# One block for the whole program, and half of the output projection's operands made under the last attention item

## The chip, the cores and the metric

The kernel runs on the 8 cores of one Trainium2 chip: two dies, cores 0 to 3 and cores 4 to 7. All cores run the same program on their own share of the data and don't talk to each other. The metric is the device time of one execution, taken from the slowest core, in microseconds (us). The five engines of a core each run their own list of instructions in order: TensorE (PE, with its weight loads PEld), VectorE (DVE), ScalarE (ACT), GpSimd (POOL) and SyncE (SP), which only issues transfers here. They wait for each other through semaphores: an instruction adds to one, and `wait_ge` holds an engine until it has reached a value.

## The reference

One decoder layer on 2048 prompt rows and 8 samples of 4 rows each, with a paged latent cache:

```python
h = rms_norm(x, norm_pre);  z = h @ w_in                      # 1024 -> 2208 columns
c_q, c_kv, k_r, u_pool, u_conv, gate = split(z)
q = rms_norm(c_q, q_norm) @ w_uq                              # 8 heads, 64 + 32 rotary
c_kv = rms_norm(c_kv, kv_norm);  k_r = rope(k_r)              # both are outputs too
q_abs = einsum(q_nope, w_uk)
s = (q_abs . c_kv + rope(q_rope) . k_r) * scale;  p = softmax(causal s);  o_lat = p . c_kv
o_att = einsum('blhr,rhd->blhd', o_lat, w_uv)                 # 512 columns
y_pool = (trailing means of u_pool over 2, 4, 8, 16 rows - u_pool) @ pool_w * pool_scale   # 256 columns
y_conv = silu(layer_norm(depthwise_conv31(glu(u_conv)))) @ conv_pw                         # 256 columns
mixed = concat(o_att, y_pool, y_conv) * silu(gate)            # 1024 columns
out = x + rms_norm(mixed @ w_out, norm_post)
```

## The kernel before

Each core makes the latents and rotary keys of all 2048 rows for itself, and owns 4 strips of 64 prompt rows and one sample of 4 rows: 260 columns. Everything is float32; where a product is to be exact it is made in three passes, of a high part (a copy rounded by ACT) and a low part (the rest, by DVE): hi·hi, lo·hi, hi·lo. So each slab of 128 columns of `w_in` or `w_out` (512 KB, loaded by SP into one of the four places of `ring`) is split by `split_slab` (lines 646 to 656): ACT writes the high part (line 656), DVE the low one (line 651), into one of three places. The order in each engine's list is fixed by lists of steps written out by hand, the same for all engines.

**Stage 1** (`stage1`, lines 117 to 643; its own `nc.Block`, line 234): for each of 17 tiles ("places") of rows, `tile` makes the products (lines 387 to 391); step COPY, ADD and Z give the row's columns and their squares; every four tiles (a quad) have a tail: E1, E2 (line 639, DVE), the powers and `rope` on POOL (lines 312 to 330), `normal_latents` (line 583), `three_keys` (line 505, ACT, which also waits until the keys of the quad before have been stored), `turn_latents` on PE (lines 434 and 438: 438 turns the keys that line 505 wrote), STORE (lines 265 and 266, SP) and E6 (lines 490, 492, 590, 593). Behind tile 16 come step OWN (PE: squares of the own rows and two query products; ACT and DVE: the splits of slabs 2, 3 and 4, lines 546 and 627), step POOL (one product) and step CONV (one product, line 663). SP loads slabs 0 to 3 at tiles 8 to 11, the query weights (1.4 MB, line 255) behind tile 16, and slabs 4 and 5 at OWN (line 244). SP's last instruction waits for all stores (line 302). Then the block ends: every engine waits for every other.

**Stage 1b and stage 2** share a second `nc.Block` (line 1723); each engine's list of stage 2 follows that of stage 1b. Stage 1b (`extras`, lines 759 to 774) starts with the turned row of root factors (`rows`, line 877), which ACT copies (line 955) and DVE multiplies in, then the remaining slab products, the queries, the decode attention (`dl`, `dk`, `ds`, `dn`, `dm`, ...) and the gates `g`. `dm` on PE (line 915) waits for the maxima that DVE makes (line 1081). DVE's first instruction there is `same` (line 1013), a sum over the unit matrix used only by the decode attention.

**Stage 2** is the prompt attention: 8 items of a strip and four heads. Item i has T (the first turns of the probabilities), R (the denominators, line 1336, which wait for DVE's line 1461), and V in two halves: values (line 1322) and turns (line 1310), the copies between them by ACT (line 1385) and DVE (line 1437). S is the scores of a later pair. DVE also runs the 62 taps of the convolution (`run_taps`, lines 706 and 710); the last 4 are in V(5,1). Small work of the other branches is put behind some halves by `filler_at` (line 1179): MEAN waits for all taps, and VAR, VROWS, PW use one PSUM bank `MB` in turn, each waiting until the one before it was read (`misc`).

**Stage 3** (`stage3`, lines 1527 to 1677, its own `nc.Block`, line 1558, behind the end of the second): four pairs of heads go through `w_uv` (line 1578), DVE gates them (line 1635), ACT and DVE make the high and low parts of the 8 blocks of `mixed` (lines 1610 and 1631), and PE makes 8 products of 24 matmuls (line 1589), the first of which waits block by block for its operand (`BLOCKS`, line 1553). Then come the squares, the norm, the addition of x (`xres`, loaded at line 1561) and the stores.

## Time and profile before

| what | us |
| --- | --- |
| median of 3 runs | 304.78 (303.58 to 304.94) |
| the profiled execution's own time | 302.94 |
| its span, slowest core (core 6) | 301.4 |
| spans of cores 0, 2, 6, 4 | 300.8, 301.1, 301.4, 299.6 |
| spans of cores 1, 3, 5, 7 | 294.7, 296.4, 295.0, 294.7 |
| busy, core 6: PE, DVE, ACT, POOL | 274.4, 197.3, 143.5, 63.5 |

The span runs from the first to the last instruction of a core; the execution's own time holds it and 1.5 us around it. Times in the text are from the start of the core's span. A clock of 1.0 is TensorE's upper level (2.4 GHz), 0.5 the lower one (1.2 GHz).

### The profile page before, as it was taken

What the parts mean: (1) busy time and instruction counts of PE and PEld (TensorE: products, weight loads), DVE (VectorE), ACT (ScalarE), POOL (GpSimd) and SP (SyncE); (2) the same over time, 40 slices, a digit from 0 to 9 for tenths busy, and PEclk for the clock granted to TensorE, in tenths of its full rate; (3) what the DMA queues carried; (4) which work ended last, traced back from release to release, by engine and by line L of the source; (5) the groups of instructions that cost most, each with busy time, mean ns of one, the idle gap of its engine ahead of it and who ended that gap; (6) DMA issues with size and microseconds to landing.
All of it is one profiled execution on the core that took longest, in us unless ns stands there. A gap on an engine that the chain in (4) does not pass through costs nothing. (4 is left out here: it accounts for less than half of the span.)

```text
span 301.4 us, 6061 instructions; the slowest of 8 cores (294.7 to 301.4 us)
## 1 busy us (share of the span) xinstructions
PE 274.4 (91%) x1820; PEld 242.8 (81%) x1826; DVE 197.3 (65%) x428; ACT 143.5 (48%) x325; POOL 63.5 (21%) x92
## 2 busy tenths in 40 slices
PE   7799989899879999998999999999999999889970
PEld 7699989799768998887986777687777888679960
DVE  1355789998523777946667579799898723366515
ACT  3426786874524353464617543553444542463310
POOL 1014085838342600000008400000000001001223
PEclk9799999999979999999999999999999999999995
DMA  5978868709134960465424000000000000083004
GB/s 142 299 253 247 234 202 235 231 25 344 52 86 120 310 218 2 102 166 133 151 52 138 1 2 1 0 2 0 3 0 1 2 0 0 3 301 121 0 2 142
DMA packets 21583, 32.59 MB, mean 108 GB/s; under 512 B 9452, under 2 KB 14704, under 8 KB 21424
## 3 DMA queue, kind: packets, MB, share of 16 engines
q1 hardware_dynamic: 20384, 30.43, 33.4%
q0 software_dynamic: 448, 1.31, 1.7%
q10 hardware_dynamic: 720, 0.46, 0.5%
q8 instruction: 16, 0.26, 0.4%
q14 instruction: 15, 0.12, 0.1%
HBM read 28.94 MB, written 2.47 MB: 104 GB/s over the span
## 5 line engine op out<-in xcount | busy, mean ns | idle before, releaser
L663 PE MATMUL ps<-xo,ws 128*128 128x260 f32 (+2 forms) x336 | 51.9, 312 | 0.2 <-DVE ws L651 0.2
L663 PEld LDWEIGHTS ps<-xo,ws 128*128 128x128 f32 x336 | 48.9, 193 | 1.2 <-issue 1.1
L388 PE MATMUL ps<-xT 128*128 128x256 f32 (+1 forms) x136 | 42.4, 313 | 3.0 <-DVE xT L559 3.0
L1322 PE MATMUL ps<-probT,lat 128*128 128x256 f32 x160 | 41.2, 383 | 1.6 <-DVE probT L1437 1.1
L389 PE MATMUL ps<-wkv,xT 128*128 128x320 f32 (+1 forms) x136 | 42.2, 312 | 0.0
L1322 PEld LDWEIGHTS ps<-probT,lat 128*128 128x128 f32 x160 | 27.8, 190 | 6.4 <-issue 3.9
L387 PE MATMUL ps<-wkv,xT 128*128 128x160 f32 (+1 forms) x119 | 29.7, 249 | 2.0 <-DVE wkv L601 2.0
L683 DVE TENSOR_REDUCE mx<-ps 128x1 f32<-128x512 f32 x40 | 26.9, 687 | 6.7 <-PE ps L675 4.3
L710 DVE SCALAR_TENSOR_TENSOR y<-aT,cols,y 128x320 f32<-128x320 f32 x60 | 29.7, 543 | 0.0
L388 PEld LDWEIGHTS ps<-xT 128*128 128x128 f32 (+1 forms) x136 | 24.9, 183 | 4.2 <-issue 3.8
L651 DVE TENSOR_TENSOR ws<-ring,ws 128x1024 fp32r<-128x1024 f32 x14 | 17.3, 1240 | 16.0 <-ACT ws L656 15.7
L1385 ACT ACTIVATE probT<-ps 128x512 f32<-128x512 f32 x20 | 12.0, 598 | 31.8 <-PE ps L1310 31.8
L697 ACT ACTIVATE prob<-ps,nm 128x512 f32<-128x512 f32 x38 | 25.6, 690 | 2.6 <-DVE nm L692 2.6
L389 PEld LDWEIGHTS ps<-wkv,xT 128*128 128x128 f32 (+1 forms) x136 | 25.3, 186 | 0.0
L1589 PEld LDWEIGHTS ps<-mixed,out_w 128*128 128x128 f32 x192 | 23.1, 188 | 0.4 <-issue 0.4
L387 PEld LDWEIGHTS ps<-wkv,xT 128*128 128x128 f32 (+1 forms) x119 | 21.8, 183 | 2.1 <-issue 2.1
L1589 PE MATMUL ps<-mixed,out_w 128*128 128x260 f32 x192 | 23.4, 283 | 0.0
L1310 PE MATMUL ps<-ident,prob 128*128 128x128 f32 x160 | 22.8, 273 | 0.2
L1310 PEld LDWEIGHTS ps<-ident,prob 128*128 128x128 f32 x160 | 19.3, 141 | 3.7 <-issue 1.0
L1437 DVE COPY probT<-ps 128x512 f32<-128x512 f32 x20 | 13.8, 689 | 11.5 <-PE ps L1310 11.0
L672 PE MATMUL ps<-latT,qa 128*128 128x512 f32 x40 | 17.8, 444 | 1.1 <-ACT own_place L697 0.7
L656 ACT ACTIVATE ws<-ring 128x1024 fp32r<-128x1024 f32 x14 | 14.5, 1047 | 8.8 <-DMA ring<-in_slabs 5.6
(222 smaller groups left out, 498.5 us busy)
## 6 DMA issues: line engine op xcount, KB each, us to landing
ring<-in_slabs SPq DMA_DIRECT2D x24, 512.0 KB, 4.7
tile_place<-in_xT SPq DMA_DIRECT2D x12, 512.0 KB, 5.6
ring<-in_xT SPq DMA_DIRECT2D x4, 512.0 KB, 7.8
own_place<-in_xo SPq DMA_DIRECT2D x4, 388.0 KB, 5.8
xres<-in_xo SPq DMA_DIRECT2D x1, 1040.0 KB, 5.8
out_ckv_p<-lat SPq DMA_DIRECT2D x4, 256.0 KB
own_place<-in_w_uq SPq DMA_DIRECT2D x1, 1024.0 KB, 7.0
qst<-qr SPq DMA_DIRECT2D x24, 32.0 KB, 2.6
```

What stands on the lines that cost most here:

```text
L387: pe.matmul(z_of(p, 0), xT[:, p % 2, 1, kc, 0:rows], wkv[:, kc, 0, :], start=False, stop=False)
L388: pe.matmul(pairs, xT[:, p % 2, 0, kc, 0:rows], xT[:, p % 2, :, kc, 0:rows], start=(kc == 0), stop=(kc == KC - 1))
L389: last = pe.matmul(both, xT[:, p % 2, 0, kc, 0:rows], wkv[:, kc, :, :].rearrange("p i n -> p (i n)"), start=(kc == 0), stop=(kc == KC - 1))
L651: eng.tensor_tensor(ws[place][:, 1, :, :], raw, f32(ws[place][:, 0, :, :]), ALU.subtract).then_inc(s["slab_lo"], 1)
L663: last = pe.matmul(out, w[:, pw, kc, :], x(px, kc), start=(kc == 0 and m == 0), stop=(kc == KC - 1 and m == 2))
L672: pe.matmul(bank[:, :], q_hi, k["latT"][:, 0, keys], start=True, stop=False)
L683: dve.reduce_max(dst, src, AXX).then_inc(k["mx_done"], 1)
L697: act.activation(dst, bank[:, :], ACT.Exp, bias=k["nm"][:, n, 1:2], accum_out=k["dsum"][:, n, j:j + 1]).then_inc(k["exp"], 1)
L710: dve.scalar_tensor_tensor(y[:, c, :, :], src, tap, y[:, c, :, :], ALU.mult, ALU.add).then_inc(k["conv"], 1)
L1310: last = pe.transpose(TB[fill_no[x] % 2][:, at:at + P], prob[:, (2 * i + e) % 4, kt * P:(kt + 1) * P], ident[:, :])
L1322: last = pe.matmul(OB[:, 0:2 * P], lat[:, kt, :], probT[:, fill_no[x] % 4, at:at + 2 * P], start=(kt == 0), stop=(kt == top))
L1589: last = pe.matmul(OB[m % 2][:, 0:NO], ws[m % SPLITS][:, pw, kc, :], mixed2[:, px, kc, :], start=(q == 0 and t == 0), stop=(q == KC - 1 an ...
```

## The change

The bodies of `stage1` and `stage3` lose their own block and join the second one, so that the program is one block. What the ends of the blocks had made safe is now waited for where it is needed. Beside that, loads, splits, `same`, the fillers and the making of the operands move:

```diff
 # stage1, SP
-                        if n == PLACES - 1:
-                            load_query_weights()
                     if step == "OWN":
                         for m in range(2):
                             sp.wait_ge(s["wq_lo"], m + 1)
                             load_slab(m + SLOTS)
-                sp.wait_ge(s["outs"], 32 * (QUADS + 1))
+                        load_query_weights()
+                    if step == "POOL":
+                        for m in range(2):
+                            sp.wait_ge(k["w_lo"], m + 1)
+                            load_slab(m + 2 + SLOTS)
 # stage1, ACT and DVE (SPLIT_IN = {"OWN": (2, 3), "POOL": (4,)})
-                    elif step == "OWN":
-                        for m in range(2, 2 + SPLITS):
+                    elif step in ("OWN", "POOL"):
+                        for m in SPLIT_IN[step]:
                             split_slab(...)
 # stage1b, SP
+            sp.wait_ge(*k["zeroed"])
             (the two history loads)
-            for n in (0, 1):
-                load_slab(FIRST + SLOTS + n)
+            sp.wait_ge(*done(("sum", 0)))
             sp.dma_start(cos_q, ...)
-            sp.dma_start(mask4[:, :], ...)
+                if x == ("n", 0):
+                    sp.wait_ge(*k["keys_turned"]); sp.wait_ge(*k["keys_stored"])
+                    sp.dma_start(mask4[:, :], ...)
 # stage1b, PE: new waits
+                if kind == "rows":   pe.wait_ge(*k["z_read"])
+                if x == ("c", 1):    pe.wait_ge(*k["turned_read"])
 # stage1b, DVE: the sum moves from the head of the list into the step dl 0
-            dve.reduce_sum(same[:, :, :], turned, AXX).then_inc(s["same"], 1)
+                elif kind == "dl" and n == 0:
+                    dve.wait_ge(*k["keys_stored"])
+                    dve.reduce_sum(same[:, :, :], turned, AXX).then_inc(s["same"], 1)
 # stage2
-        filler_at = {("V", 3, 0): [("PL", 0)], ("V", 3, 1): [("PL", 1)], ("V", 6, 0): [("MEAN", 0)],
-                     ("V", 6, 1): [("VAR", 0)], ("V", 7, 0): [("VROWS", 0)], ("V", 7, 1): [("PW", 0), ("PW", 1)]}
+        filler_at = {("V", 3, 0): [("PL", 0)], ("V", 3, 1): [("PL", 1)], ("V", 5, 1): [("MEAN", 0)],
+                     ("V", 6, 0): [("VAR", 0)], ("V", 6, 1): [("VROWS", 0)], ("V", 7, 0): [("UV", 0), ("UV", 1)],
+                     ("V", 7, 1): [("PW", 0), ("PW", 1)]}
+                elif step[0] == "UV":       # PE
+                    pe.wait_ge(k["olat_in"], 1); pe.wait_ge(s["ob_free"], len(items) - 1); pe.wait_ge(s["exp"], len(units))
+                    head_values(pe, k, SB[2 + step[1]], step[1])
+                    if step == LAST:        # ACT, LAST = ("V", 7, 1)
+                        act.wait_ge(*k["pool_mixed"])
+                        for q in (0, 1): mixed_hi(act, k, q)
+                        take(act, copy, xs[0], 0)
+                        for c in range(2): activated(c)
+                        take(act, copy, xs[2], 0)
+                        for q in (2, 3):
+                            act.wait_ge(k["mix"], q - 1); mixed_hi(act, k, q)
+                    if step == LAST:        # DVE
+                        for hp in (0, 1): gate_heads(dve, k, SB[2 + hp], hp)
+                        for q, x in ((0, xs[1]), (2, xs[3])):
+                            mixed_lo(dve, k, q)
+                            if q == 0: mixed_lo(dve, k, 1)
+                            take(dve, copy, x, 1)
+                        mixed_lo(dve, k, 3)
 # stage3
-        BLOCKS = (4, 5, 6, 7, 0, 1, 2, 3)
+BLOCKS = (4, 5, 0, 1, 6, 7, 2, 3)
-            sp.dma_start(xres[:, :, :], ...)          # was SP's first
+                if m == KC - 2:                       # SP, behind the load of slab 6 of w_out
+                    sp.wait_ge(*k["all_turned"]); sp.dma_start(xres[:, :, :], ...)
+            pe.wait_ge(*k["items_out"])               # PE: head pairs 2 and 3 only
+            for hp in (2, 3):
+                if hp == 3: pe.wait_ge(k["mix"], 1)
+                head_values(pe, k, UB[hp], hp)
+            act.wait_ge(*k["conv_mixed"])             # ACT: operands 4 to 7
+            for q in range(HP, KC):
+                if BLOCKS[q] < HP: act.wait_ge(k["mix"], BLOCKS[q] + 1)
+                mixed_hi(act, k, q)
+            for q in (4, 5):                          # DVE
+                mixed_lo(dve, k, q); gate_heads(dve, k, UB[q - 2], q - 2)
+            for q in (6, 7): mixed_lo(dve, k, q)
```

`head_values`, `gate_heads`, `mixed_hi` and `mixed_lo` are the old lines 1575 to 1579, 1634 and 1635, 1610, and 1629 to 1631, made functions. `conv_mixed` is the count at which both PW blocks are gated, `pool_mixed` that of PL, `items_out` that all eight items are in `olat`. The operands lie where the probabilities of item 6 lay, `xres` where those of item 7 lay. The first wait of PE's UV step is for GpSimd's copy at line 1270.

## Rows read from the trace of the kernel before

**Rows 1.** Spans of two cores, with their mean granted clock.
```profile
core 2: 301.1 us, clock 0.983
core 6: 301.4 us, clock 0.978
```
**Rows 2.** Timeline of PE, core 6: start, us, line, operation, idle before and releaser.
```profile
79.30 0.61 PE L438 MATMUL ps<-ident,kr 128*96 128x128 f32 x4 [1.34 <-ACT kr L505]
...
86.15 0.61 PE L438 MATMUL ps<-ident,kr 128*96 128x128 f32 x4 [1.99 <-ACT kr L505]
86.52 6.06 PE L663 MATMUL ps<-xo,ws 128*128 128x388 f32 x24
93.05 0.62 PE L877 MATMUL ps<-ident,root_x 128*128 128x128 f32 x4 [0.48 <-PEq L234]
```
**Rows 3.** The same stretch of PE on core 2.
```profile
86.87 0.61 PE L438 MATMUL ps<-ident,kr 128*96 128x128 f32 x4 [2.00 <-ACT kr L505]
87.26 4.50 PE L663 MATMUL ps<-xo,ws 128*128 128x388 f32 x24
92.64 0.62 PE L877 MATMUL ps<-ident,root_x 128*128 128x128 f32 x4 [0.88 <-PEq L234]
```
**Rows 4.** Timeline of ACT at the end of stage 1, core 6.
```profile
76.56 1.06 ACT L656 ACTIVATE ws<-ring 128x1024 fp32r<-128x1024 f32 x1 [5.59 <-DMA ring<-in_slabs]
...
93.75 1.28 ACT L955 ACT_TABLE_LOAD   x1 [6.31 <-PE ps L877]
```
**Rows 5.** Timeline of DVE there, core 6.
```profile
72.19 2.65 DVE L651 TENSOR_TENSOR ws<-ring,ws 128x1024 fp32r<-128x1024 f32 x2 [0.26 <-DVE mean_x L624]
77.72 1.23 DVE L651 TENSOR_TENSOR ws<-ring,ws 128x1024 fp32r<-128x1024 f32 x1 [2.88 <-ACT ws L656]
...
80.19 0.16 DVE L639 SCALAR_TENSOR_TENSOR y<-y 128x4 f32<-128x4 f32 x1 [0.58 <-ACT junk L480]
...
92.90 1.07 DVE L1013 TENSOR_REDUCE same<-ident 128x128 f32<-128x512 f32 x1 [4.67 <-PEq L234]
```
**Rows 6.** Timeline of SP's queue there, core 6: issues.
```profile
64.36 0.35 SPq L255 DMA_DIRECT2D own_place<-in_w_uq  x1
...
68.12 1.92 SPq L244 DMA_DIRECT2D ring<-in_slabs  x2
```
**Rows 7.** Busy engines in two stretches; the last three: clock, DMA share, GB/s.
```profile
65.00:70.00 5.00, 5.00 (x43) 5.00 (x42) 4.94 (x12) 4.12 (x11) 1.26 (x2) 1.00 0.63 200
70.00:75.00 5.00, 5.00 (x43) 4.90 (x43) 4.58 (x10) 0.97 (x2) 4.86 (x8) 1.00 1.01 346
```
**Rows 8.** Timeline of PE at dm, core 6.
```profile
140.77 0.29 PE L915 MATMUL ps<-ident,mx_d 128*128 128x128 f32 x1 [0.97 <-DVE mx_n L1081]
```
**Rows 9.** Timeline of ACT at gate 0, core 6.
```profile
127.83 1.28 ACT L976 ACT_TABLE_LOAD   x1 [3.12 <-DVE gt L1069]
```
**Rows 10.** Timeline of PE at items 6 and 7, core 6.
```profile
227.40 1.04 PE L1310 MATMUL ps<-ident,prob 128*128 128x128 f32 x8
...
249.71 0.41 PE L1336 MATMUL ps<-ident,den 128*128 128x128 f32 x2 [0.18 <-DVE den L1461]
```
**Rows 11.** Timeline of DVE: the last taps, VROWS, the gating of PW 1.
```profile
226.24 1.92 DVE L710 SCALAR_TENSOR_TENSOR y<-aT,cols,y 128x320 f32<-128x320 f32 x4
...
253.72 0.75 DVE L1518 TENSOR_TENSOR yc<-yc,ps 128x260 f32<-128x260 f32 x2
...
262.58 0.43 DVE L1524 TENSOR_TENSOR mixed<-ps,gates 128x260 f32<-128x260 f32 x1 [0.45 <-PE ps L1366]
```
**Rows 12.** Timeline of PE between stage 2 and stage 3, core 6.
```profile
263.32 1.10 PE L1578 MATMUL ps<-olat,w_uv 128*64 128x260 f32 x8 [0.85 <-PEq L1729]
...
266.60 23.36 PE L1589 MATMUL ps<-mixed,out_w 128*128 128x260 f32 x192
```
**Rows 13.** Timeline of ACT: table loads about the start of stage 2.
```profile
159.17 1.28 ACT L697 ACT_TABLE_LOAD   x1 [2.16 <-DVE nm L692]
...
161.93 1.28 ACT L697 ACT_TABLE_LOAD   x1
```

More of the change, by code:

```diff
@@ L185, in stage1 @@
         WARM_START, WARM_TILE = 16, 6
+        SPLIT_IN = {"OWN": (2, 3), "POOL": (4,)}
         def rows_of(p):
@@ L862, in _ @@
                 kind, n = x
+                if kind == "rows":
+                    pe.wait_ge(*k["z_read"])
+                if x == ("c", 1):
+                    pe.wait_ge(*k["turned_read"])
                 b, count = number[x] % NE, number[x] // NE
@@ L1112, in _, with head_values, gate_heads, mixed_hi @@
                     conv_tap(dve, k, m)
+BLOCKS = (4, 5, 0, 1, 6, 7, 2, 3)
+def head_values(pe, k, bank, hp):
+    for e in range(2):
+        h = 2 * hp + e
+        last = pe.matmul(bank[e * VDIM:(e + 1) * VDIM, 0:NO], k["w_uv"][:, h * VDIM:(h + 1) * VDIM], k["olat"][:, h, :], start=True, stop=True)
+    last.then_inc(k["uv"], 1)
+def gate_heads(dve, k, bank, hp):
+    dve.wait_ge(k["uv"], hp + 1)
+    dve.tensor_tensor(k["mixed"][:, hp, :], bank[:, 0:NO], k["gates"][:, hp, :], ALU.mult).then_inc(k["mix"], 1)
+def mixed_hi(act, k, q):
+    act.activation(k["mixed2"][:, 0, BLOCKS[q], :], k["mixed"][:, BLOCKS[q], :], ACT.Copy).then_inc(k["mix_hi"], 1)
+def mixed_lo(dve, k, q):
+    kc = BLOCKS[q]
+    dve.wait_ge(k["mix_hi"], q + 1)
+    dve.tensor_tensor(k["mixed2"][:, 1, kc, :], k["mixed"][:, kc, :], f32(k["mixed2"][:, 0, kc, :]), ALU.subtract).then_inc(k["mix_lo"], 1)
 def stage2(nc, a, k, block):
@@ L1187, in stage2 @@
         m_no = {x: n for n, x in enumerate(m_users)}
+        k["pool_mixed"], k["conv_mixed"] = ((s["m_free"], m_no[x] + 1) for x in (("PL", 1), ("PW", 1)))
+        k["all_turned"], k["items_out"] = (s["tb_done"], len(fills)), (s["ob_free"], len(items))
         def pw_bank(n):
@@ new lines, in _ @@
+        @block.sync
+        def _(sp):
+            for m in range(SLOTS, KC):
+                sp.wait_ge(s["slab_lo"], m - SLOTS + 1)
+                sp.dma_start(ring[:, m % SLOTS, :, :], a["slabs"][S_OUT + m, :, :, :]).then_inc(k["slab_ld"][m % SLOTS], 16)
+                if m == KC - 2:
+                    sp.wait_ge(*k["all_turned"])
+                    sp.dma_start(xres[:, :, :], a["xo"][:, :, H0:NX]).then_inc(s["x_ld"], 16)
+            for m in DVE_BLOCKS:
+                sp.wait_ge(s["y"], DVE_BLOCKS.index(m) + 1)
+                sp.dma_start(a["yT"][m * P:(m + 1) * P, :], oT[:, m, :]).then_inc(s["stored"], 16)
+            sp.wait_ge(s["stored"], 16 * KC)
@@ new lines, in _ @@
+        @block.scalar
+        def _(act):
+            act.wait_ge(*k["conv_mixed"])
+            for q in range(HP, KC):
+                if BLOCKS[q] < HP:
+                    act.wait_ge(k["mix"], BLOCKS[q] + 1)
+                mixed_hi(act, k, q)
+            for m in range(KC):
+                act.wait_ge(s["out"], m + 1)
+                if m >= 2:
+                    act.wait_ge(s["sq_sum"], max(m - 2, 1))
+                act.activation(sq[:, m % 2, :], OB[m % 2][:, 0:NO], ACT.Square, scale=D_MODEL ** -0.5).then_inc(s["sq"], 1)
+                if m + SPLITS < KC:
+                    split_slab(act, s, k, ws, slab_used, S_OUT + m + SPLITS, False, S_OUT)
+            for n, m in enumerate(POOL_BLOCKS):
+                act.wait_ge(s["pool_y"], n + 1)
+                act.dma_start(a["yT"][m * P:(m + 1) * P, :], oT[:, m, :]).then_inc(s["stored"], 16)
@@ new lines, in _ @@
+        @block.gpsimd
+        def _(pool):
+            pool.wait_ge(s["sq"], 2)
+            pool.tensor_tensor(sq_sum[:, :], sq[:, 0, :], sq[:, 1, :], ALU.add).then_inc(s["sq_sum"], 1)
+            for m in range(2, KC - 1):
+                pool.wait_ge(s["sq"], m + 1)
+                pool.wait_ge(s["sq_sum"], m - 1)
+                pool.tensor_tensor(sq_sum[:, :], sq_sum[:, :], sq[:, m % 2, :], ALU.add).then_inc(s["sq_sum"], 1)
+            pool.wait_ge(s["ve"], 1)
+            pool.tensor_tensor(rs[:, :], ve[:, :], k["half"][:, :].broadcast_to([P, len(CUTS)]), ALU.pow).then_inc(s["rs"], 1)
+            pool.wait_ge(s["x_ld"], 16)
+            for m in POOL_BLOCKS:
+                pool.wait_ge(s["norm"], m + 1)
+                pool.tensor_tensor(oT[:, m, :], oT[:, m, :], xres[:, m, :], ALU.add).then_inc(s["pool_y"], 1)
@@ L1727, in build @@
         k["ws3"] = [sb(f"out_w{n}", [P, 2, KC, P], F32R) for n in range(SPLITS)]
+        with ExitStack() as operands:
+            k["mixed2"] = operands.enter_context(nc.sbuf_tensor("mixed2", [P, 2, KC, NO], F32R))
         stage2(nc, a, k, block)
+        stage3(nc, a, k, block)
         main.close()
-        stage3(nc, a, k)
 def _columns(np, v, n):
```

909 lines of the change are left out of this document (437 added, 472 removed).

## The prediction

> **What bounds the kernel now.** I read the views in this order: the cores, then the timeline of each engine about the two ends of blocks, then the waits of PE behind them, then the last two items.
>
> The cores first [rows 1]. Cores 0, 2 and 6 end together near 301 us, the odd ones six or seven us earlier. From the turned row (line 877) on, cores 2 and 6 take the same 208.4 us (301.4 - 93.05; 301.1 - 92.64) [rows 1 to 3]. So the cores differ only in stage 1, and what the change brings there counts on an even core alone.
>
> At the end of stage 1 PE waits twice for the keys that ACT's line 505 writes, 1.34 and 1.99 us on core 6; the second wait is 2.00 on core 2. Behind that core 6's last product takes 6.06 us where core 2's takes 4.50 [rows 2, 3]: the granted clock had fallen to its lower level after the 2 us of idleness. Then come 0.48 or 0.88 us for the end of the block. Why the keys are late stands in the other engines' rows: ACT sat 5.59 us before the split of slab 4 because its load had not landed [rows 4], and SP had issued it at 68.12, behind 1.4 MB of query weights issued from 64.36 [rows 6]. DVE's split, and line 639 behind it, slid to 80.19 [rows 5]; from there to PE's line 438 at 86.15 it is 5.96 us of small steps on POOL, DVE and ACT [rows 2].
>
> In the middle PE is the bound, with one wait of 0.97 us at dm, for DVE [rows 8]. At the end PE goes from its last gate product to the output products with 4.1 us between (the seam's 0.85, the products through w_uv, and waits for DVE) [rows 12].
>
> **The change, part by part.** The sums are made against the profiled execution: 302.94 us, with a span of 301.4.
>
> *Loads and splits at the end of stage 1.* Slab 4 now goes ahead of the weights: it may be issued when the first query slab is split, about 65.4, and with the rate of 346 GB/s [rows 7] it lands by 70, before anyone wants it. So neither ACT nor DVE stands. DVE ends the splits of slabs 2 and 3 at 74.84 (72.19 + 2.65), does its small work for tile 16 (77.72 + 1.23 = 78.95 to 80.19, so 1.24 with ACT's square in it), and only then comes the split of slab 4, moved to POOL: 1.06 on ACT and 1.23 on DVE, one behind the other [rows 4, 5]. Line 639 runs at 74.84 + 1.24 + 2.29 = 78.4, and PE's line 438 5.96 later, at 84.3 instead of 86.15: **-1.9** on core 6. The earlier wait of 1.34 is gone in it, and about 1.4 of the later one stays, because the split now stands in front of line 639. On core 2 the same working, shifted by its 1.04 us later splits, gives 85.4 instead of 86.87: **-1.5**. Bounds: 0, if the keys are late for another reason, and -3.3, if both waits went.
>
> *The clock.* A wait of 1.4 us in place of 2.0: behind core 6's wait of 1.34 the clock stayed up, and of the two waits of 2.0 one cost it [rows 2, 3]. I take it that it stays up: **-1.5** on core 6 (6.06 - 4.50), 0 on core 2. Bounds 0 and -1.5.
>
> *The end of the first block.* PE goes straight on: **-0.5** on core 6, **-0.9** on core 2. Its new waits (z_read, turned_read) are for DVE work that ends while the last product runs. The histories, slabs 6 and 7, and the gathers are issued earlier; nobody waits for them now.
>
> *The sum `same`.* It took 1.07 us at the head of DVE's list, in the shadow of ACT's table load [rows 4, 5]. In step dl 0 it stands in a list that is the bound: from there DVE works without a gap to gate 0, for which ACT has waited 3.12 us [rows 9], ACT's split waits for that gate, DVE's next instruction for the split, and so on in turn until the maxima for which PE waits at dm [rows 8]. Nothing between absorbs it. PE's wait at dm grows from 0.97 to 2.0: **+1.0**, bounds 0 and 1.1.
>
> *MEAN behind V(5,1).* PE has ended V(5,1) at 227.40 and would turn at once [rows 10]; the four last taps run from 226.24 to 228.16 [rows 11]. In its old place MEAN was behind them by seven us; now PE waits: **+0.8**, bounds 0 and 0.8.
>
> *VAR and VROWS a half earlier.* The PE work is the same, but R of item 7 now waits for DVE behind the two VROWS multiplies (0.75) [rows 11] instead of VAR's one small instruction. R already waited 0.18 for DVE [rows 10]. PE has 0.9 us less to do ahead of it and gets there only 0.3 earlier: **+0.6**, bounds 0 and 0.8.
>
> *The end of stage 2.* PE's way from the last gate product to the output products was 4.1 us (262.5 to 266.60) [rows 12]. A head pair through w_uv takes about 0.5 us (eight matmuls in 1.10). Two pairs now stand behind V(7,0), where nothing hides them, and two remain here, 1.0 each time: 4.1 - 2.0 = **-2.1**. Bounds -1.1, if the waits for DVE stay, and -3.1, if the two early ones fell into waits of PE.
>
> *The first output product.* It starts some 1.0 us behind the last PW product, with four operands made. The fifth needs PW 1 gated, which comes 0.5 after that product's end [rows 11, 12], then a table load of ACT, 1.28 [rows 13], the high part (0.35) and the low part (0.5 with its semaphore): 2.7 us behind the PW product, while PE arrives there after 1.0 + 12 x 0.12 = 2.4. Then each further operand costs DVE a gating and a low part, 0.7, against 0.36 of PE: 0.3 + 3 x 0.3, **+1.1** with what waited there before taken off. Bounds 0 and 1.5. Without the load these waits vanish, as the fifth operand would be there at 1.4.
>
> Would there be a load? ACT's list of stage 2 begins with one at 161.93, though the same line 697 had loaded its table at 159.17 and nothing else ran between [rows 13]: these two lists share a block already, and the load comes all the same. It comes behind the list's first wait, as the one of line 955 started after PE's line 877 [rows 4]. So I keep it, behind `conv_mixed`.
>
> The Trainium skill says in "ScalarE activation tables: per-element evaluation and per-set limits", section Table sets in the compiler and the runtime, that table loads are placed per block, for the longest run of functions that a table serves. If the program's one block were that block, no load would stand at the change of stage and the sum would be 1.1 us lower, rival 1; the trace so far speaks against it, since the load at 161.93 is inside the shared block.
>
> *xres and the other loads.* SP loads slabs 4 to 6 of w_out during the attention, and xres behind all turns, near 259: 30 us before DVE wants it. Nothing, bounds 0 and 0.
>
> **Sum.** Later than stage 1: +1.0 + 0.8 + 0.6 - 2.1 + 1.1 = +1.4. Core 6: -1.9 - 1.5 - 0.5 + 1.4 = -2.5, 298.9. Core 2: -1.5 - 0.9 + 1.4 = -1.0, 300.1, now the slowest: 1.3 under 301.4, so 301.6 of own time. The median of the runs, 304.78, is 1.8 above the profiled execution; in such runs the slowest core is more likely one that lost the clock, which gains 2.5. Between 1.3 and 2.5 I take 1.6: **303.2**, own range 302.2 to 304.2.
>
> **Rivals.**
>
> 1. *No table load at stage 3.* The fifth operand is there in time: 1.1 less, 302.1. For it: the name of the change, one block. Against: rows 13.
>
> 2. *The clock falls at dm.* PE's wait there becomes 2.0 us, what core 6 had when its clock fell and core 2 when it did not [rows 2, 3]. If it falls on the slowest core, the next products take 1.5 more: 304.7, no change. It decides from the length of the wait: under 1.4 no case fell.
>
> 3. *The keys' store queues behind the slabs (slower).* ACT's line 505 for the last quad waits until the store of the third has landed. That store was issued into an idle queue; now 3.9 MB are ahead of or in it (slabs 4 to 7, the weights, the store itself) from 67.4 on. At 346 GB/s they are through at 78.6 and the store has landed near 81, before POOL's keys at 82.9. At 240 GB/s, nearer to the 200 of the stretch before [rows 7], it would be 83.6 and 85.7: line 505 is 2.8 us late, PE waits over 4 us and loses the clock: +4.3 against the forecast, 307.5. It decides at about 290 GB/s. For it speaks that the even cores get their transfers later than the odd ones; against it, that the 200 holds nearly two us in which nothing was under way, and that the 346 were measured on this core just behind.
>
> The Trainium skill's "DMA: Bandwidth & Descriptors", section Queues, rings and completion order, has a queue's descriptors consumed in ring order on each DMA engine; so slabs ahead of the store would be moved first, which is what rival 3 needs, and slab 4's wait behind the weights agrees.
>
> 4. *`same` is hidden after all and R waits no longer:* 1.6 less, 301.6; against it speaks rows 9's wait.
>
> **How the numbers follow.** Forecast 0.40, rival 1 0.13, rival 2 0.22, rival 3 0.08, rival 4 0.07; the rest, 0.10, is spread on both sides. A measurement tells about 0.5% from no change, 1.5 us here: faster means under 303.3. Faster: half of the forecast and a little (0.22), rivals 1 and 4 (0.19), 0.05 of the rest: 0.46. Slower than 306.3: rival 3, 0.03 of rival 2 and 0.03 of the rest: 0.14. No change: 0.40. The range takes in rivals 1 and 2 and leaves out rival 3: 301.3 to 305.7.
>
> **What would show it.** PE's line 438 for the last quad near 84.3 on core 6, with a wait of about 1.4; no gap before line 877; a wait at line 915 of 2.0 for DVE; a wait of 0.8 before MEAN, for DVE's taps; about 1.0 before R of item 7; a table load in stage 3 between PW's gating and the high part of block 6; waits within the first output product of 1.2 together. The forecast is wrong if the cores' difference in stage 1 grows, if line 505 waits for a transfer, or if line 915 waits under 1 us.

## The result, and the profile after

The changed kernel takes 306.8 us (median of 6 runs; the four that count in the ratio lie between 306.4 and 307.0) where the kernel before takes 304.3 beside it. The ratio is 1.0081, with a 95% interval of 1.0055 to 1.0108; a second group of runs gave 1.0095 (1.0059 to 1.0130). So it is 0.8 to 0.9% slower, where 303.2 us and "faster" had been forecast. Runs, and in profiles cores, of a die that ran at a lower clock throughout are left out of every comparison. The profiled execution took 306.99 us, with a span of 305.4 on its slowest core.

First the cores of the kernel after:

```profile
core 0: 297.8 us, clock 0.985
core 1: 304.3 us, clock 0.968
core 2: 299.8 us, clock 0.983
core 3: 302.1 us, clock 0.973
core 4: 303.7 us, clock 0.977
core 5: 305.4 us, clock 0.966
core 6: 304.4 us, clock 0.968
core 7: 298.5 us, clock 0.984
```

The order has turned round: core 0 has won 3.0 us, and cores 1 and 5, quick before, have lost 9.6 and 10.4. The clock says the same: 0.966 to 0.968 on the three slowest cores, where the slowest before had 0.978 [rows 1].

PE's timeline of core 6, at the places of [rows 2] and [rows 8] (start and length in us, engine, line and operation; in brackets the idle time before and who ended it):

```profile
82.12 0.60 PE L442 MATMUL ps<-ident,lat 128*128 128x128 f32 x4
85.83 0.61 PE L446 MATMUL ps<-ident,kr 128*96 128x128 f32 x4 [3.12 <-ACT kr L513]
86.20 6.06 PE L670 MATMUL ps<-xo,ws 128*128 128x388 f32 x24
92.10 0.60 PE L892 MATMUL ps<-ident,root_x 128*128 128x128 f32 x4
92.46 4.54 PE L670 MATMUL ps<-xo,ws 128*128 128x388 f32 x24
...
140.80 0.29 PE L930 MATMUL ps<-ident,mx_d 128*128 128x128 f32 x1 [1.97 <-DVE mx_n L1099]
...
141.20 7.55 PE L670 MATMUL ps<-xo,ws 128*128 128x260 f32 x48
```

The earlier of the two waits for keys is gone, but the later one has grown from 1.99 to 3.12 us. The clock is lost behind it as before: 24 matmuls of 388 columns take 6.06 us, and the next 24 take 4.54. At dm the wait is 1.97 where it was 0.97, and behind it the clock is lost a second time: 48 matmuls of 260 columns take 7.55 us, while at the upper level they take 6.04 (rows of `same_early` below).

On core 5, the slowest, the first of these two losses is larger:

```profile
84.28 1.06 PE L446 MATMUL ps<-ident,kr 128*96 128x128 f32 x4 [2.83 <-ACT kr L513]
84.99 6.94 PE L670 MATMUL ps<-xo,ws 128*128 128x388 f32 x24
```

There the clock fell during the wait, ahead of the turns: the granted clock from 84 to 85 us is 0.50 on core 5, while core 6 still has 1.00 until 86. So the turns take 1.06 in place of 0.61 us, and the product behind them 6.94 in place of 6.06.

ACT, POOL and SP of core 6 tell why the keys are late:

```profile
84.52 1.17 ACT L513 ACTIVATE kr<-kr,y 128x96 f32<-128x96 f32 x4 [5.06 <-DMA out_krope_p<-kr]
...
82.50 0.32 POOL L338 TENSOR_TENSOR kr<-rope 128x64 f32<-128x64 f32 x1
...
74.00 1.59 SPq L249 DMA_DIRECT2D ring<-in_slabs  x2
75.74 0.40 SPq L270 DMA_DIRECT2D out_ckv_p<-lat  x1
76.19 1.07 SPq L271 DMA_DIRECT2D out_krope_p<-kr  x1
...
78.51 0.16 DVE L646 SCALAR_TENSOR_TENSOR y<-y 128x4 f32<-128x4 f32 x1
```

DVE's E2 (line 646, before 639) ran at 78.51, and POOL had the keys ready at 82.82. ACT's line 513 (before 505) still stood until 84.52, because the stores of the third quad, latents and keys, had not landed. SP had issued them right behind slabs 6 and 7. This is rival 3's queue, though shorter than it was drawn there.

The attention and the end of stage 2 on core 6, beside [rows 10 to 12]:

```profile
229.86 1.11 PE L1403 MATMUL ps<-y,avg 128*128 128x260 f32 x4 [0.74 <-DVE y L717]
...
253.35 0.40 PE L1389 MATMUL ps<-ident,den 128*128 128x128 f32 x2 [0.91 <-DVE den L1530]
...
265.12 1.92 PE L1419 MATMUL ps<-ya,pw 128*128 128x260 f32 x8
266.97 1.10 PE L1141 MATMUL ps<-olat,w_uv 128*64 128x260 f32 x8
268.00 1.70 PE L1668 MATMUL ps<-mixed,out_w 128*128 128x260 f32 x12
270.05 1.98 PE L1668 MATMUL ps<-mixed,out_w 128*128 128x260 f32 x9 [0.35 <-DVE mixed L1160]
...
267.65 1.28 ACT L1153 ACT_TABLE_LOAD   x1 [4.44 <-DVE mixed L1603]
```

MEAN waits 0.74 for the taps and R of item 7 waits 0.91. ACT loads a table between PW's gating and the fifth operand. All three stand as predicted. In the first output product PE waits ahead of each of its last four operands, 0.35 the first time and about 0.1 three times; with the slower start behind each, this costs about 1.5 in all, where 1.2 was forecast.

Cut at the same instructions, the slowest core of each profiled execution reads so (each entry is a difference of two starts):

| stretch | before, core 6 | after, core 5 | difference |
| --- | --- | --- | --- |
| start to the own products | 70.63 | 69.72 | -0.9 |
| to E2 | 9.56 | 7.54 | -2.0 |
| to the last keys' turns on PE | 5.96 | 7.02 | +1.1 |
| to the turned row (no seam after; clock lost in both, earlier on core 5) | 6.90 | 7.49 | +0.6 |
| to dm | 47.72 | 48.70 | +1.0 |
| to the first scores | 15.10 | 16.60 | +1.5 |
| to the first PW product | 104.61 | 107.74 | +3.1 |
| to the last transposes (line 1680, before 1601) | 32.39 | 30.68 | -1.7 |
| to the end | 8.53 | 9.91 | +1.4 |

The first row moves by itself: over the eight cores its mean is 69.75 before and 69.66 after, while single cores lie between 68.1 and 71.7. The other rows were taken apart on the chip.

### The profile page after: what moved, and what is told of

Read it like the earlier page. It is cut to its first block, busy times and chain, and to the rows that moved or that the text cites. A ratio compares the mean times of both kernels' runs of the same rounds, so it can differ in the third digit from the quotient of the medians.

```text
span 305.4 us, 6063 instructions; the slowest of 8 cores (297.8 to 305.4 us)
## 1 busy us (share of the span) xinstructions
PE 277.0 (91%) x1826; PEld 244.8 (80%) x1826; DVE 197.4 (65%) x428; ACT 143.7 (47%) x325; POOL 63.4 (21%) x92
## 4 chain that ended last, share of the span: by engine, by line
PE 56%; DVE 13%; ACT 9%; issue 9%; DMA 8%; SPq 2%; DVEq 1%; POOL 1%; ACTq 0%; POOLq 0%
PE ps L670 11%; PE ps L1668 7%; PE ps L1375 7%; PE ps L1363 4%; DMA ident<-in_ident 3%; PE ps L679 3%; PE ps L680 3%; PE ps L682 3%; PE ps L681 3%; PE ps L396 3%; DMA out_krope_p<-kr 3%; DMA row<-in_row 3%; PE ps L397 2%; PE ps L897 2%; ACT prob L704 2%
## 5 line engine op out<-in xcount | busy, mean ns | idle before, releaser
L670 PE MATMUL ps<-xo,ws 128*128 128x260 f32 (+2 forms) x336 | 54.3, 322 | 0.2 <-DVE ws L658 0.2
L670 PEld LDWEIGHTS ps<-xo,ws 128*128 128x128 f32 x336 | 51.4, 202 | 1.2 <-issue 1.1
L658 DVE TENSOR_TENSOR ws<-ring,ws 128x1024 fp32r<-128x1024 f32 x14 | 17.3, 1242 | 13.2 <-ACT ws L663 12.9
L1443 ACT ACTIVATE probT<-ps 128x512 f32<-128x512 f32 x20 | 11.9, 597 | 28.9 <-PE ps L1363 28.9
L1668 PE MATMUL ps<-mixed,out_w 128*128 128x260 f32 x192 | 24.3, 284 | 0.6 <-DVE mixed L1160 0.3
L565 DVE TENSOR_TENSOR xT<-tile_place,xT 128x1024 fp32r<-128x1024 f32 (+1 forms) x13 | 16.4, 1259 | 3.4 <-ACT xT L472 3.4
```

What stands on the lines that cost most here:

```text
L658: eng.tensor_tensor(ws[place][:, 1, :, :], raw, f32(ws[place][:, 0, :, :]), ALU.subtract).then_inc(s["slab_lo"], 1)
L670: last = pe.matmul(out, w[:, pw, kc, :], x(px, kc), start=(kc == 0 and m == 0), stop=(kc == KC - 1 and m == 2))
L1668: last = pe.matmul(OB[m % 2][:, 0:NO], ws[m % SPLITS][:, pw, kc, :], mixed2[:, px, kc, :], start=(q == 0 and t == 0), stop=(q == KC - 1 an ...
```

## The experiments

### `same`: back in the changed kernel, and late in the kernel before

```diff
+dve.wait_ge(*k["keys_stored"])          # same_early: ahead of DVE's list of stage 1b
+dve.reduce_sum(same[:, :, :], turned, AXX).then_inc(s["same"], 1)
 for x in taking:
...
-elif kind == "dl" and n == 0:           # and no longer here
```

> The changed kernel, with the sum `same` back at the head of DVE's list of stage 1b (behind the wait for the last store). Theory A (the added time sits in two waits, and the clock is lost behind each): PE's wait at dm goes from 1.97 back to 1.0 us on every core, the distance from the turned row to dm from 48.7 to 47.7, and no core shows the lower clock behind dm, so dm to the first scores is 15.1 everywhere where it was 16.6 on four cores. The slowest core had both: 306.8 - 1.0 - 1.5 = 304.3 us. Theory B (the clock falls by chance, whatever the length of the wait): only 1.0 comes back, 305.8, and some cores still fall behind dm. Theory C (DVE's head of the list is late because the last store lands late): the gated query (cqz) starts over 0.3 us later behind the turned row and eats part of the 1.0.

Measured: ratio to before 0.9994 (0.9944 to 1.0045). The wait at dm is 0.97 to 1.01 on all eight cores, rows to dm 47.7, and no core loses the clock behind it. PE of core 6:

```profile
137.98 0.29 PE L930 MATMUL ps<-ident,mx_d 128*128 128x128 f32 x1 [0.98 <-DVE mx_n L1097]
...
138.38 6.04 PE L670 MATMUL ps<-xo,ws 128*128 128x260 f32 x48
```

The 48 matmuls that took 7.55 us take 6.04. Theory A holds. C fell: `same` waited for the last store until 90.06, but the gated query still came 2.65 us behind the turned row, against 2.64 on core 0 of the changed kernel.

> The kernel before, with nothing changed but the sum `same`, moved from the head of DVE's list to step dl 0. Theory A: PE's wait at dm goes from 0.97 to 2.0 us on every core, and the clock falls behind it on some: +1.0 where it stays, +2.5 where it falls, 305.8 to 306.5 against 304.3. Theory B (one of the other parts makes the wait grow, since the shared block shifts everything): the wait stays under 1.3 and the time at 304.3.

Measured: 1.0037 (0.9999 to 1.0075). The wait at dm is 1.95 to 2.06 on all cores, and two of the eight (5 and 7) lose the clock there. This edit alone makes the 1.0 and the risk of 1.5. The expected 1.005 lies inside the interval.

### The loads at the end of stage 1

```diff
 if step == "STORE":
     store_latents(n)
+if step == "STORE" and n == QUADS:      # slabs_behind: here instead of at step POOL
+    for m in range(2):
+        sp.wait_ge(k["w_lo"], m + 1)
+        load_slab(m + 2 + SLOTS)
```

> The changed kernel, with the loads of slabs 6 and 7 issued behind the last store instead of at step POOL. Theory A (they stand ahead of the keys' store, for whose landing ACT waits): ACT's three_keys of the last quad waits for POOL again and not for a DMA, PE's wait for the last keys goes from 1.9 to 3.2 us down to 1.4 to 1.7 on every core; about half of the cores that lost the clock there keep it. Median 306.8 - 1.5 - some of 1.5 = 304.8 us, between 304 and 305.5. Theory B (it is the 1.4 MB of query weights, issued 5 us earlier, or the store's own time, that delays the landing): ACT still waits for the DMA, PE's wait stays over 2 us, 306.5.

Measured: 1.0031 (0.9997 to 1.0066). On all eight cores POOL releases ACT and no core loses the clock at the keys. PE's wait is 1.64 to 1.70 on all of them. ACT and PE of core 6:

```profile
81.35 1.17 ACT L512 ACTIVATE kr<-kr,y 128x96 f32<-128x96 f32 x4 [3.60 <-POOL kr L337]
...
82.67 0.61 PE L445 MATMUL ps<-ident,kr 128*96 128x128 f32 x4 [1.66 <-ACT kr L512]
83.03 4.52 PE L669 MATMUL ps<-xo,ws 128*128 128x388 f32 x24
```

Theory A again, so slabs 6 and 7 were what delayed the store: the 1.4 MB of query weights stand ahead of it here too. This run also showed something nobody had expected: cores 0 and 1 took 13.4 and 13.2 us from the last transposes to the end. The last group of experiments takes that up.

```diff
+                        if n == PLACES - 1:     # weights_first: beside slabs_behind
+                            load_query_weights()
                     if step == "OWN":
...
-                    load_query_weights()
```

> The changed kernel with slabs 6 and 7 behind the last store and, beside it, the query weights issued ahead of slabs 4 and 5 again, as before the change. It tells what the order of slab 4 and the weights is worth. Theory A (slab 4 behind 1.4 MB lands late where the transfers are slow): own products to E2 stays near 7.5 on the cores with fast transfers and grows to 8.5 to 10 on three to five others; the slowest core 1 to 2 us worse than with slabs 6 and 7 behind alone (ratio then 1.0031), 1.006. Theory B (the split of slab 4 now has two microseconds more, since it stands behind tile 16's square, and covers it): 7.5 on all cores, and the same time.

Measured: 1.0052 (1.0020 to 1.0083). Of the six cores that count two took 8.03 and 8.48 us to E2 and then waited 2.06 and 2.27 us for the keys; both lost the clock. One took 7.70 and waited 1.85, and three took 7.54 or 7.55. Between A and B: the split's new place hides most of the late landing. With the weights behind, all cores take 7.54, and in the kernel before they took 6.5 to 9.9. This is where the change wins on a slow core (2.0 of 9.56) and loses on a quick one (1.0 against 6.50).

### Does the wait take the clock?

```diff
+for _ in range(8):                      # dummies: ahead of the wait for the last keys, into KB,
+    pe.matmul(KB[:, 0:P], k["avg"][:, :], k["avg"][:, :], start=True, stop=True)
 pe.wait_ge(s["kr3"], q + 1)             # and the same ahead of dm; before_dummies: the keys alone
```

> The changed kernel, with eight matmuls of the averaging matrix (about 1.4 us of PE) into the free bank ahead of each of the two waits: for the last keys and for the maxima at dm. Nothing else changes. Theory A (the clock falls because PE stands): the waits shrink to what is left, 0.5 to 1.8 at the keys and 0.6 at dm, PE's next steps start when they did, and no core falls behind dm, at most one or two behind the keys: 306.8 - 1.5 to 3 = 304.5 us. Theory B (the clock falls at that place for another reason): the same number of cores fall, 306.8.

Measured: 1.0023 (0.9998 to 1.0048). No core falls at either place, where in the two profiled executions of the changed kernel 8 of the 14 cores that count fell at the keys and 7 at dm. PE of core 2:

```profile
82.45 1.95 PE L446 MATMUL ps<-avg 128*128 128x128 f32 x16
85.28 0.61 PE L449 MATMUL ps<-ident,kr 128*96 128x128 f32 x4 [0.89 <-ACT kr L516]
85.65 4.54 PE L673 MATMUL ps<-xo,ws 128*128 128x388 f32 x24
...
136.60 1.95 PE L932 MATMUL ps<-avg 128*128 128x128 f32 x16
138.73 0.29 PE L934 MATMUL ps<-ident,mx_d 128*128 128x128 f32 x1 [0.19 <-DVE mx_n L1103]
139.12 3.16 PE L673 MATMUL ps<-xo,ws 128*128 128x260 f32 x24
```

The eight calls are sixteen instructions of PE and take 1.95 us, and PE took the keys 5.9 to 6.9 us behind E2, no later than in the changed kernel (5.9 to 7.4). Work that nobody needs won some 0.6% against the changed kernel (1.0023 here, 1.0081 and 1.0095 in its own groups). The Trainium skill says in "TensorE: Matmul & The Clock Gate", section What's actually happening, that the throttled state is the default and activity releases it, which agrees with this pair of kernels.

> The kernel before, with eight matmuls of the averaging matrix (some 1.4 us of PE) ahead of the wait for the last keys and nothing else. Theory A (the wait of 2.0 costs the clock): none of the cores falls there, where three or four did; the cores that fell get 1.5 us back, which are the slowest, and the ratio is 0.995 to 0.998. Theory B (what the slow cores gain brings them nearer to their neighbours, and the last stores take it back): no core falls, but the last transposes to the end grow over 9 us in some pairs, and the ratio is 0.999 to 1.001. On cores whose wait was 0.65 to 1.3 the eight matmuls are longer than the wait and cost up to 0.7, which there doesn't count.

Measured: 0.9994 (0.9952 to 1.0036). None fell behind that wait, and one (core 4) fell at 78.5, ahead of the dummies. The slowest core came to its last transposes at 291.0 where it had been 292.9, but the ends took 9.3 to 12.0 us, 10.4 in the mean, against 8.4, and no gain shows. That is what theory B says; the interval is too wide to exclude A's 0.995 to 0.998.

Counted over all profiled executions, at the keys without the two kernels with dummies:

| where, and PE's wait | cores that lost the clock |
| --- | --- |
| last keys, under 1.95 us (45 of them 1.3 to 1.95) | 0 of 82 |
| last keys, 1.95 to 2.05 | 7 of 12 |
| last keys, over 2.05 | 18 of 22 |
| dm, under 1.3 (8 of them behind the dummies) | 0 of 86 |
| dm, 1.40, 1.78 and 1.83 | the last of 3 |
| dm, over 1.9 | 21 of 43 |

### The convolution's fillers

```diff
-filler_at = {..., ("V", 5, 1): [("MEAN", 0)],
-             ("V", 6, 0): [("VAR", 0)], ("V", 6, 1): [("VROWS", 0)], ("V", 7, 0): [("UV", 0), ("UV", 1)],
+filler_at = {..., ("V", 6, 0): [("MEAN", 0)],
+             ("V", 6, 1): [("VAR", 0)], ("V", 7, 0): [("VROWS", 0), ("UV", 0), ("UV", 1)],
```

> The changed kernel, with MEAN, VAR and VROWS of the convolution at the places they had before (behind the value halves 6,0, 6,1 and 7,0); the two early head pairs stay behind 7,0. Theory A: the wait of 0.75 before MEAN goes, the wait before R of item 7 goes from 0.91 back to 0.2, all else the same: -1.45 us, 305.3. Theory B (the early places were bought for the end of the stage: VROWS behind 7,0 makes the activation late, and with it both PW products): the two waits go, but PE waits 1 to 1.5 us before the first PW product, and the time is 306.5 to 307.

Measured: 1.0041 (0.9991 to 1.0091). On every core the wait before MEAN is gone and the one before R of item 7 is back at 0.18. From the first scores to the first PW product it is 106.1 us instead of 107.7, and nothing behind it changes (30.68 to the last transposes). So 1.6 us come back at no price in this profile, and the early places bought nothing. The interval of the ratio is too wide to show the gain beside 1.0081.

### Both waits put back

same_slabs joins the edits of same_early and slabs_behind.

> The changed kernel with both waits put back: `same` at the head of DVE's list and slabs 6 and 7 behind the last store. Theory A (these two waits and the clock behind them are the loss): no core loses the clock at either place, the way from the own products to dm is 7.54 + 5.88 + 4.73 + 47.72 on all, and the slowest core is 2.5 to 4 us below the changed kernel, ratio to before 0.995 to 0.999. Theory B (the convolution's waits of 0.75 and 0.73 and the table load are as large a part, and the neighbours now end together): ratio 1.000 to 1.003, as 8.5 us at the end become 10 to 13.

> The changed kernel once more, unchanged, to have its time beside the other kernels of this group and eight more cores to count. From the own products to E2 7.54, at the keys a wait of 1.7 to 3.2 with ACT behind the store's landing on most cores, the clock lost there on 3 to 6 cores, at dm 1.97 and the clock lost on 2 to 4, rows to dm 48.7, from the last transposes to the end 8.4 where the neighbour is over 4 us away and 10 to 12 where it is within 2.5. Ratio to before 1.005 to 1.010.

Measured, beside each other: the changed kernel 1.0095. Of same_slabs only two runs count, 303.4 and 303.7 us, where the kernel before has a median of 304.5: no interval. Its profile has no fall at either place (core 5 falls between them, at 94.2), the waits at dm at 0.91 to 1.01, and ends of 10.6 to 12.5 us, 11.4 in the mean. So the sum up to the last transposes is A's, 3.5 us below the changed kernel in the mean over the cores (289.3 against 292.8), and the end takes 2.2 back, as B said.

### A version that beats both

The kernel `best` has `same` early, slabs 6 and 7 behind, the fillers back, and this:

```diff
 # stage 2's list of ACT, at its end (in stage 3's before)
+act.wait_ge(*k["conv_mixed"])
+for q in range(HEADS // 2, KC):
+    if BLOCKS[q] < HEADS // 2:
+        act.wait_ge(k["mix"], BLOCKS[q] + 1)
+    mixed_hi(act, k, q)
```

> The changed kernel with four edits together: `same` at the head of DVE's list, slabs 6 and 7 behind the last store, MEAN, VAR and VROWS at their old places, and the high parts of the last four operands at the end of stage 2's list of ACT, so that the table load comes behind them. Theory A (costs add up along the path, and the end is free): up to the last transposes each core is 1.0 (dm) + 0.9 (keys) + 1.6 (fillers) + 0.5 (high parts) earlier than in the changed kernel, plus 1.5 for each fall of the clock that no longer happens: the slowest core 4 to 6 us less than 306.8, 302 us, and from the last transposes to the end 8.3 to 8.8 on every core. Theory B (two neighbouring cores share the way out of the last stores): the last transposes come near 288.5 to 291 on all cores, nearly together, and from there to the end it takes 10 to 13.5 us in the pairs that come within 3 us of each other: 303.5 to 305 us, no faster than before (1.000 to 0.995).

Measured: 0.9873 (0.9837 to 0.9909), 299.4 us beside 302.9. The time lies below what both theories gave (302, and 303.5 to 305), partly because the kernel before stood at 302.9 in this group. The ends, 9.1 to 11.9 us, are longer than A's 8.3 to 8.8; there B was nearer. From the first PW product to the last transposes it takes 29.40 instead of 30.68 us. The 1.28 between them is the length of the table load: ACT begins the fifth operand's high part 2.55 us behind the first PW product, 3.83 in the changed kernel. The waits in the first output product are gone but for one under 0.1. The load comes now ahead of the first square, where nobody waits for it (ACT of core 2 in best_e2, the next kernel):

```profile
256.29 0.73 ACT L1152 ACTIVATE mixed<-mixed 128x260 fp32r<-128x260 f32 x2 [4.45 <-DVE mixed L1607]
257.67 0.42 ACT L1152 ACTIVATE mixed<-mixed 128x260 fp32r<-128x260 f32 x1 [0.65 <-DVE mixed L1147]
258.35 0.42 ACT L1152 ACTIVATE mixed<-mixed 128x260 fp32r<-128x260 f32 x1 [0.25 <-DVE mixed L1147]
260.12 1.28 ACT L1694 ACT_TABLE_LOAD   x1 [1.35 <-PE ps L1672]
```

The last edit leaves ACT's split of slab 4 where it is, and puts DVE's behind the last quad's latents:

```diff
-if step in ("OWN", "POOL"):
-    for m in SPLIT_IN[step]:
+if step == "OWN" or (step == "E3" and n == QUADS):
+    if step == "E3":
+        normal_latents(n)
+    for m in SPLIT_IN["OWN" if step == "OWN" else "POOL"]:
         split_slab(dve, ...)
```

> The last kernel, and DVE's split of slab 4 behind the last quad's latents (E3) instead of ahead of E2. Theory A: E2 comes 5.5 to 6 us behind the own products instead of 7.54, PE's wait of 1.7 for the last keys falls under 0.3, and the turned row comes 1.5 earlier: 1.5 us less than the last kernel. Theory B (the split is then late for the first product of stage 1b, or pushes E3): PE waits as long elsewhere before the second product of stage 1b, no gain. In either case the end stretches if the neighbours end together, so that the whole may bring only half of it.

Measured: 0.9829 (0.9791 to 0.9868), and a second time 0.9825 (0.9796 to 0.9854). DVE and PE of core 2:

```profile
74.05 0.17 DVE L647 SCALAR_TENSOR_TENSOR y<-y 128x4 f32<-128x4 f32 x1 [0.58 <-ACT junk L487]
...
79.18 1.22 DVE L659 TENSOR_TENSOR ws<-ring,ws 128x1024 fp32r<-128x1024 f32 x1
...
80.16 0.60 PE L445 MATMUL ps<-ident,kr 128*96 128x128 f32 x4
80.52 4.51 PE L671 MATMUL ps<-xo,ws 128*128 128x388 f32 x24
```

E2 comes 5.45 us behind the own products (7.54 before), and no core waits for the last keys any more. The turned row comes 16.3 us behind the own products; it was 20.2 in the changed kernel and 20.0 in the kernel before, in the mean over the cores.

> The kernel with the five edits once more, for its time beside the two below and a second look at its cores: from the own products to the turned row 16.3, no clock lost at the keys or at dm, from the last transposes to the end 11 to 12.5 where both neighbours come there within 2 us, 9 to 10 where they are 2.5 to 3.5 apart. Ratio to before 0.980 to 0.986.

### The end, where neighbours meet

From the last transposes to the end a core normalises, adds and stores 1.06 MB in eight stores. In slabs_behind core 0 came to its last transposes at 291.2 together with core 1. Core 3 came there at 288.3, 3.6 us ahead of core 2. The windows of both (stretch, length, then busy time and instructions of PE, PEld, DVE, ACT and POOL, granted clock, share of the DMA engines, GB/s):

```profile
core 0: us, PE busy (x) PEld busy (x) DVE busy (x) ACT busy (x) POOL busy (x), PEclk, DMA share, GB/s
...
294.00:296.00 2.00, 0.00 (x0) 0.00 (x0) 2.00 (x8) 0.00 (x0) 1.57 (x2) 0.50 0.66 208
296.00:298.00 2.00, 0.00 (x0) 0.00 (x0) 0.75 (x3) 0.00 (x0) 0.00 (x0) 0.50 1.16 153
298.00:300.00 2.00, 0.00 (x0) 0.00 (x0) 0.00 (x0) 0.00 (x0) 0.00 (x0) 0.50 1.16 126
300.00:302.00 2.00, 0.00 (x0) 0.00 (x0) 0.00 (x0) 0.00 (x0) 0.00 (x0) 0.50 0.33 49
...
core 3: us, PE busy (x) PEld busy (x) DVE busy (x) ACT busy (x) POOL busy (x), PEclk, DMA share, GB/s
...
292.00:294.00 2.00, 0.00 (x0) 0.00 (x0) 1.53 (x5) 0.00 (x0) 0.77 (x1) 0.50 0.79 265
294.00:296.00 2.00, 0.00 (x0) 0.00 (x0) 0.00 (x0) 0.00 (x0) 0.00 (x0) 0.50 0.47 153
```

Core 3 moves 265 GB/s at its best and ends 9.0 us behind its transposes. Core 0 moves 126 to 153 from 296 to 300 with its DMA engines taken the whole time, and ends 13.4 behind. All pairs (0 and 1, 2 and 3, ...) of the kernels with full stores:

| last transposes of the two apart | pairs | to the end, mean | from, to |
| --- | --- | --- | --- |
| under 1 us | 12 | 11.9 us | 11.1, 13.4 |
| 1 to 2 | 10 | 11.3 | 10.0, 12.5 |
| 2 to 3 | 13 | 10.2 | 9.1, 12.0 |
| 3 to 4 | 8 | 9.4 | 8.6, 10.4 |
| over 4 | 11 | 8.6 | 8.0, 9.4 |

It is the neighbour that counts, not the chip: in the kernel before cores 0, 2, 4 and 6 came there between 291.4 and 292.9 and took 8.2 to 8.6 us each, because their neighbours were 4 to 6.5 us ahead. The Trainium skill says in "HBM Reference", section Specifications (TRN2), that the two cores of a domain share its bandwidth, and gives about 358 GB/s for each when both stream. That two share agrees with the table above. The figure does not: these stores got 126 to 153 while both cores stored, less than half of it, and the measurement decides. What on the way limits them is not shown.

To see whether the stores are the cause, half of them were left out:

```diff
-a["yT"][m * P:(m + 1) * P, :], oT[:, m, :]              # half_stores (on best), e2_half_rows (on best_e2)
+a["yT"][m * P:(m + 1) * P, 0:NO // 2], oT[:, m, 0:NO // 2]
...
+if m >= 4:                                               # e2_half_blocks: the stores of blocks 4 to 7 alone
```

> The kernel with the four edits, but the right half of every row of the output yT is not written (130 instead of 260 values a row, as many stores). Theory B (the last stores of neighbouring cores share one way): from the last transposes to the end no pair takes over 9 us, where the full stores take 10 to 13.5 in pairs that end together; the time falls by 2 to 4 us. Theory A (the long ends have another cause: a late semaphore, the notification at the end): the pairs that end together take as long as with the full stores, and the time falls by under 1 us.

> The kernel with the five edits, without the stores of the first four of the eight row blocks of yT (four stores instead of eight, whole rows); all arithmetic stays, and the last store starts when it did. Theory B (neighbours share the way of the stores): half as much waits when the last store is issued, so from the last transposes to the end it takes 8 to 9 us on all cores instead of 11 to 12.5, and the time falls by 2.5 to 3.5 us. Theory A (a fixed cost at the end): still 11 and more, time falls under 1 us.

> The kernel with the five edits, all eight stores but only the left half of each row (520 instead of 1040 bytes a row). If the shared way goes by bytes: as with half of the blocks, 8 to 9 us, and 2.5 to 3.5 us less. If it goes by packets (as many as with whole rows): 10 to 11.5 us, and 1 to 1.5 less; the 9.8 us of one pair with half rows so far point to this.

Measured, from the last transposes to the end, mean over the cores: 10.2 us in best and 8.9 in half_stores (four cores, in three of the pairs, took 9.3 to 9.9, over the 9 that B allowed); 11.6 in best_e2 (two profiles), 9.6 with half rows (9.2 to 10.1), 8.7 with half blocks (8.0 to 9.2). So the stores make the long ends, and their bytes count. That their number counts too is likely, but argued from two kernels that also differ in which stores are left. The times fell by 1.2 to 1.8 us, less than the 2 us and more that theory B gave: 298.2 beside 299.4; 297.1 (half blocks) and 296.6 (half rows) beside 298.3. In the profile of half blocks the own products began at 70.0, 0.9 later than in best_e2_again. Whether that is all of the difference stays open.

## Why the prediction was wrong

**The step that failed first: the cost of the keys' store, taken as nothing.** Of the loads the prediction says "neither ACT nor DVE stands", and of the gathers and slabs 6 and 7 that "nobody waits for them now". The queue went into rival 3, at 0.08. Everything up to DVE was right: E2 was forecast at 78.4 on core 6 and ran at 78.51 (part of that closeness is luck: the own products began 0.34 later than before, and from there to E2 it took 7.54 where 7.8 was forecast). But PE's line was then at 85.83 and not at 84.3, because the store landed near 84.5. The rival's sum had the landing at 81 at the higher rate and 85.7 at the lower; the truth lay between. slabs_behind shows it: with these 2 loads behind the store, PE runs 5.87 behind E2 (5.96 forecast), and its wait is 1.66 (about 1.4 forecast).

**The clock, term -1.5, came out at 0 on core 6, and at a further loss on core 5.** "I take it that it stays up" hung on the wait of 1.4. The rule behind it, from one fall in two waits of 2.0 and none under 1.4, has proved good: at 1.64 to 1.70 it stays up on every core. But the wait was 3.12, and 2.83 on core 5, where the clock fell already during it.

**`same` and rival 2.** +1.0 was right (the way from the turned row to dm grew by 0.97 in the mean), and so was the way to it: DVE's list absorbs nothing. The clock behind it was the even chance that the rival's two rows had shown: 22 of the 44 waits over 1.8 us lost it. What was mis-sized is its chance for the *slowest* of eight cores. The falls hit four cores of eight in this profile, so that the slowest is nearly always one of them. A chance of 0.22 for a thing that happens on half of the cores, where the metric is a maximum, was the second failure.

**"What the change brings there counts on an even core alone."** It brought all cores to 7.54 between the own products and E2: -2.0 on core 6, but +1.0 on core 1, which then met the same store and the same clock. Cores 1 and 5 had slack of 6.5 us and used it up.

**The later part, forecast +1.4 with the clock up, is +2.3** (core 0, from the turned row to the last transposes: 199.8 before, 202.2 after). MEAN +0.75 (0.8 forecast) and R +0.73 (0.6) are right. The end of stage 2 with the first output product was to give 1.0 and gave 0.1: behind the first PW product it is 1.69 shorter, but ahead of it, apart from the two waits, 1.6 longer. Of that 1.03 are the two head pairs; the other 0.5 was not found. The table load came, as forecast against rival 1. The runs price it at 1.28, near the forecast's 1.1 for that step.

**The end of the block: -0.5 forecast, -0.64 measured** (5.37 to 4.73 on cores that keep the clock).

**What was not in the sum at all** is the end behind the last transposes, 8.5 us taken as fixed. The slowest core of the changed kernel took 9.9, as its neighbour was 2.2 us away. The change had brought the neighbours together, and they take part of any gain back.

So the slowest core was forecast at -1.3 (300.1, core 2) and came out at +4.0 (305.4, core 5) in the profiled executions. Cut at the same places, the 5.3 between the two are, but for rounding:

- +1.1 from E2 to the last keys, for the store;
- +2.6 from there to the turned row: the forecast's core 2 keeps its clock and takes 4.9, core 5 took 7.49;
- +1.5 for the clock behind dm;
- +1.0 for the later part, from the first scores to the last transposes;
- +1.4 for the end;
- -2.2 that the forecast did not earn: core 5 began its own products 1.9 earlier than core 2 had before, which the change did not do, and came to E2 0.2 sooner.

The largest of these is the clock behind the last keys. The store's delay costs less by its own length than by what the wait does to the clock.

## What to carry to other kernels

When loads are moved ahead, look for stores on the same queue whose landing an engine waits for; the price is not the load's but that of the wait which ends last, and slabs 6 and 7, needed by nobody for ten microseconds, cost it here. Where a wait is added on PE, ask what it makes of the clock: waits of 1.0 us cost their length, waits of 2.0 us cost 1.5 more on half of the cores, and the slowest core is one of these. Before a gain is priced at its full size, look whether all cores get it together, since neighbours that end together store at half the speed.

## What the runs showed of the hardware

- Neighbouring cores share the way of their stores: 1.06 MB at the end take 8.6 us, with the normalising and adding ahead of them, when the neighbour is over 4 us away, and 11.9 when it is within 1 us.
- PE's clock is kept through a wait by matmuls that nobody reads: 1.95 us of them per wait, no fall on 16 occasions.
- Of 82 waits under 1.95 us for the last keys none lost the clock; of 22 over 2.05 us four kept it, one of them on core 2 of the changed kernel, of 2.79 us. A fall cost 1.5 us where it came behind the wait, and more where it came within it (core 5 of the changed kernel).
- A table load of 1.28 us stands at the head of ACT's list of a stage although the same line had run without one just before (line 1153 of the changed kernel at 262.50, and with a load at 267.65). It moved behind the copies when these stood at the end of the list before (best: 29.40 in place of 30.68 us).
